# Query norm taken out of the queries and put into the exponential's scale, and three stores moved into the attention's block

## The diff under test

The queries leave PSUM multiplied by the gain column alone. Their squares are taken straight from PSUM, and the sums over a head are made with a stationary of 32 columns, head t on partitions 32t to 32t+31. The sums of the prompt's tokens are copied to SBUF and turned by ten PE transposes, so that token rows lie on partitions; the sums of squares of x are brought to the same place by ten matmuls with one moving column. From both, one small tensor (128 partitions, 10 units by 4 heads) gives the norm's factor, with one root and one reciprocal over 40 columns. The factor is used in the attention: as the scale column of the exponential, and, with a minus sign, for the bias from the maximum. `INV`, the four wide reciprocals and multiplications, and the roots between them are gone. The split of chunk 9 now stands ahead of the take of the last query, and the third and fourth `moving_lo` ahead of the third split of weights. The Exp function is called once at the block's end on ACT. The stores of keys, values and window are issued by SP inside `_attend`, which also waits for them.

```diff
-def _attend(nc, g, units, scale, room, turned_last=None):
+def _attend(nc, g, units, scale, room, turned_last=None, keep=()):
...
-                if x.sink is None:
+                if x.scales is not None:
+                    last = dve.tensor_tensor(nm, mx, x.scales[1], ALU.mult)
+                elif x.sink is None:
                     last = dve.tensor_scalar(nm, mx, -scale, None, ALU.mult)
...
-                        last = act.activation(probs(u)[0:r, q, 0:x.W], src, ACT.Exp, bias=stat(u, 1)[0:r, q:q + 1], scale=scale,
+                        last = act.activation(probs(u)[0:r, q, 0:x.W], src, ACT.Exp, bias=stat(u, 1)[0:r, q:q + 1],
+                                              scale=scale if x.scales is None else x.scales[0][:, q:q + 1],
...
+        if keep:
+            @block.sync
+            def _(sp):
+                for dst, src in keep:
+                    g.store(sp, dst, src)
+                sp.wait_ge(g.stored.sem, g.stored.at(g.stores[0]))
...
                 def ready(c):
                     pe.wait_ge(w_split.sem, w_split.at(c + 1))
                     pe.wait_ge(free.sem, free.at(c - 1))
+                    if c >= 6:
+                        pe.wait_ge(qsquared.sem, qsquared.at(c - 5))
...
-                g.sum_squares(pe, 5)
+                    for n in range(2):
+                        last = pe.matmul(PS[32 * t:32 * t + 32, 6 + n, :], g.ONES128[:, 0:32], QSQ[t % 2][:, n * 512:(n + 1) * 512], start=True, stop=True)
+                    last.then_inc(qsummed.sem, 1)
+                def sum_samples():
+                    for t in range(HEADS):
+                        last = pe.matmul(PS[32 * t:32 * t + 32, 2, 0:S], g.ONES128[:, 0:32], QSS[:, t, :], start=True, stop=True)
+                def mean_tokens():
+                    for j in range(NBLK + 2):
+                        last = pe.matmul(PS[:, 2, S + j:S + j + 1], block, g.ONES[:, 0:1], start=True, stop=True)
+                def turn_sums():
+                    for j in range(NBLK + 2):
+                        last = pe.transpose(PS[:, 3 + j // 4, (j % 4) * P:(j % 4 + 1) * P], block, g.IDENT[:, :])
...
                 query_chunk(7)
                 sum_queries(2)
                 value_chunk(8)
+                sum_queries(3)
+                sum_samples()
+                mean_tokens()
                 value_chunk(9)
-                sum_queries(3)
                 value_chunk(10)
+                turn_sums()
                 value_chunk(11)
...
             def _(act):
-                act.activation(INV[:, 0:1024].rearrange("p (a b) -> p a b", b=512), PS[:, 6:8, :], ACT.Sqrt, bias=g.EPSC[:, 0:1])
...
                 square_query(0)
-                act.wait_ge(qnormed.sem, qnormed.at(0) + 1)
-                root_query(0)
                 square_query(1)
-                root_query(1)
                 square_query(2)
-                root_query(2)
                 raise_weights(8)
                 raise_weights(9)
                 square_query(3)
                 raise_weights(10)
-                root_query(3)
+                act.activation(ROWS.rearrange("p (a b) -> p a b", b=512), PS[:, 6:8, :], ACT.Copy)
+                act.activation(SPREAD, ..., ACT.Copy).then_inc(qkept.sem, 1)
                 raise_weights(11)
+                act.activation(VAR, VAR, ACT.Sqrt).then_inc(rooted.sem, 1)
+                act.activation(XMEAN[:, 0:1], g.EPSC[:, 0:1], ACT.Exp)
...
             def _(dve):
                 lower_weights(2)
-                dve.wait_ge(rooted.sem, rooted.at(1))
-                dve.reciprocal(INV, INV).then_inc(dve_own.sem, 1)
                 lower_tile(2)
+                lower_tile(3)
                 take_keys(1)
                 lower_weights(3)
...
                 take_query(1)
-                norm_query(1)
                 take_query(2)
-                norm_query(2)
                 lower_weights(8)
+                lower_weights(9)
                 take_query(3)
-                lower_weights(9)
                 lower_weights(10)
-                norm_query(3)
+                dve.tensor_scalar(XMEAN, PS[:, 2, S:S + NBLK + 2], EPS, EPS * EPS, ALU.mult, ALU.add)
                 lower_weights(11)
+                dve.tensor_tensor(VAR, sums, XMEAN..., ALU.add).then_inc(varied.sem, 1)
+                dve.reciprocal(VAR, VAR).then_inc(dve_own.sem, 1)
+                dve.tensor_scalar(SCALE, VAR, HD_X ** -0.5, None, ALU.mult)
+                dve.tensor_scalar(NEGATIVE, VAR, -HD_X ** -0.5, None, ALU.mult)
...
-    run(keep_memory)
...
-    run(keep_window)
```

More of the change, by code:

```diff
@@ L1396, with __init__ @@
 class Unit:
-    def __init__(self, rows, G, W, keys, scores, outputs, place, bank, first=True, last=True, mask=None, sink=None):
+    def __init__(self, rows, G, W, keys, scores, outputs, place, bank, first=True, last=True, mask=None, sink=None, scales=None):
         self.rows, self.G, self.W, self.keys, self.scores, self.outputs, self.place = rows, G, W, keys, scores, outputs, place
-        self.bank, self.first, self.last, self.mask, self.sink = bank, first, last, mask, sink
+        self.bank, self.first, self.last, self.mask, self.sink, self.scales = bank, first, last, mask, sink, scales
 def _memory_early(g, io, l):
@@ L1523, in value_chunk @@
                         pe.wait_ge(free.sem, free.at(7))
+                        pe.wait_ge(qsquared.sem, qsquared.at(3))
                     hi, lo = (b[c % 2][:, 0:1024].rearrange("p (k n) -> p k n", n=512) for b in (g.WHI, g.WLO))
@@ L1533, in sum_queries @@
                     pe.wait_ge(qsquared.sem, qsquared.at(t + 1))
[L1534 to L1538, removed]
-                g.sum_squares(pe, 5)
+                    for n in range(2):
[4 more added lines that the diff above has]
+                        last = pe.matmul(PS[32 * t:32 * t + 32, 2, 0:S], g.ONES128[:, 0:32], QSS[:, t, :], start=True, stop=True)
+                    last.then_inc(qsummed.sem, 1)
+                def mean_tokens():
+                    pe.wait_ge(spread.sem, spread.at(1))
+                    for j in range(NBLK + 2):
+                        block = g.ACC[:, j * P:(j + 1) * P] if j < NBLK else XS[:, j - NBLK].rearrange("p a b -> p (a b)")
+                        last = pe.matmul(PS[:, 2, S + j:S + j + 1], block, g.ONES[:, 0:1], start=True, stop=True)
+                    last.then_inc(meaned.sem, 1)
+                def turn_sums():
+                    pe.wait_ge(qkept.sem, qkept.at(1))
+                    pe.wait_ge(free.sem, free.at(8))
+                    for j in range(NBLK + 2):
+                        block = ROWS[:, j * P:(j + 1) * P] if j < NBLK else SPREAD[:, j - NBLK].rearrange("p a b -> p (a b)")
+                        last = pe.transpose(PS[:, 3 + j // 4, (j % 4) * P:(j % 4 + 1) * P], block, g.IDENT[:, :])
+                    last.then_inc(qturned.sem, 1)
                 for c in range(4):
@@ L1572, in square_query @@
                     act.wait_ge(free.sem, free.at(4 + t + 1))
[L1573 to L1583, removed]
+                    if t >= 2:
+                        act.wait_ge(qsummed.sem, qsummed.at(t - 1))
+                    b = 3 * (t % 2)
+                    act.activation(QSQ[t % 2][:, 0:768].rearrange("p (a b) -> p a b", b=384), PS[:, b:b + 2, 0:384], ACT.Square)
+                    act.activation(QSQ[t % 2][:, 768:SEQ], PS[:, b + 2, 0:256], ACT.Square)
+                    act.activation(QSS[:, t, :], PS[:, b + 2, 256:320], ACT.Square).then_inc(qsquared.sem, 1)
                 raise_weights(1)
@@ L1630, in take_query @@
                     for ps, a, m, rows in g.pieces(3 * (t % 2)):
-                        last = dve.tensor_tensor(g.cut(R, 4 + t, a, m, rows), ps, INV[:, a:a + m].rearrange("p (r b) -> p r b", r=rows) if rows > 1 else INV[:, a:a + m], ALU.mult)
+                        last = dve.tensor_scalar(g.cut(R, 4 + t, a, m, rows), ps, COL[:, 9:10], None, ALU.mult)
                     last.then_inc(free.sem, 1)
-                def norm_query(t):
-                    dve.wait_ge(qrooted.sem, qrooted.at(3 * t + 3))
-                    dve.reciprocal(QROOT, QROOT).then_inc(dve_own.sem, 1)
-                    dve.wait_ge(dve_own.sem, dve_own.next())
-                    dve.scalar_tensor_tensor(R[:, 4 + t, :], R[:, 4 + t, :], COL[:, 9:10], QROOT, ALU.mult, ALU.mult).then_inc(qnormed.sem, 1)
                 lower_weights(1)
@@ L1643, in _ @@
                 lower_weights(2)
-                dve.wait_ge(rooted.sem, rooted.at(1))
-                dve.reciprocal(INV, INV).then_inc(dve_own.sem, 1)
-                dve_own.next()
                 lower_tile(2)
+                lower_tile(3)
                 take_keys(1)
                 lower_weights(3)
-                for t in range(3, KT):
+                for t in range(4, KT):
                     lower_tile(t)
@@ L1722, in place @@
             return act.activation(STAGE[bt], PS[:, bank, :], ACT.Copy)
```

(2 more changed lines are left out.)

72 lines of the change are left out of this document (36 added, 36 removed).

## What the kernel has to compute

```python
def _mem_kv(mem, w_kv, kn_g):
    k, v = jnp.split(mem @ w_kv, 2, axis=-1)
    return _rms_norm(k.reshape(B, N_MEM, H_X, HD_X), kn_g), v.reshape(B, N_MEM, H_X, HD_X)

def _mem_attend(h, mk, mv, w_q, qn_g, w_o):
    q = _rms_norm((h @ w_q).reshape(B, L, H_X, HD_X), qn_g)
    s = jnp.einsum('blhd,bmhd->bhlm', q, mk) * (HD_X ** -0.5)
    p = jax.nn.softmax(s, axis=-1)
    o = jnp.einsum('bhlm,bmhd->blhd', p, mv)
    return o.reshape(B, L, H_X * HD_X) @ w_o

# in each layer
h = _rms_norm(x, norm_mem_g)
mk, mv = _mem_kv(mem, ...) if prompt else (st['mem_k'][l], st['mem_v'][l])
x = x + _mem_attend(h, mk, mv, ...)
```

## Baseline

| | us |
|---|---|
| median of three runs | 3503.75 (3501.15 to 3505.41) |
| the profiled execution, its own time | 3503.83 |
| its span, first to last instruction | 3501.9 |
| PE busy in the span | 3114.9 |
| mean granted PE clock, share of full speed | 0.919 |

### Its profile

One profiled execution on the slowest core, in us unless ns is written; L12 is line 12 of the kernel. 1 busy time (PEld: TensorE's weight loads), 2 busy tenths in 40 slices (PEclk: granted clock), 3 DMA queues, 4 the chain that ended last, 5 costly groups with the idle time before them and its releaser, 6 DMA issues. The chain is left out here.

```text
span 3501.9 us, 44117 instructions
## 1 busy us (share of the span) xinstructions
PE 3114.9 (89%) x18087; PEld 2958.4 (84%) x18087; DVE 1693.7 (48%) x1804; ACT 577.2 (16%) x918; POOL 1166.2 (33%) x609
## 2 busy tenths in 40 slices
PE   7988678789999999998978788679878999999999
PEld 6987478679999999997977678449757999999999
DVE  4153455546626345254056535654654743626444
ACT  3111112142000000002122221251233100000000
POOL 3231133013434344433246433103203334434343
PEclk9999689899999999999965689789989999999999
DMA  3111031301111111113100121012131111111112
GB/s 118 43 37 25 23 99 48 127 28 54 37 48 46 42 48 36 48 36 106 36 7 14 37 61 37 1 32 93 48 115 52 41 44 47 43 47 42 42 48 77
DMA packets 274511, 176.43 MB, mean 50 GB/s; under 512 B 15134, under 2 KB 261278, under 8 KB 274398
## 3 DMA queue, kind: packets, MB, share of 16 engines
q1 hardware_dynamic: 274398, 174.84, 16.4%
HBM read 158.56 MB, written 16.27 MB: 50 GB/s over the span
## 5 line engine op out<-in xcount | busy, mean ns | idle before, releaser
L327 PE MATMUL psum<-moving_hi,w_hi 128*128 128x384 f32 (+1 forms) x3888 | 1284.6, 330 | 87.4 <-DVE moving_lo L384 36.5
L329 PE MATMUL psum<-moving_hi,w_lo 128*128 128x384 f32 (+1 forms) x3888 | 1278.8, 329 | 0.0
L328 PE MATMUL psum<-moving_lo,w_hi 128*128 128x384 f32 (+1 forms) x3888 | 1278.7, 329 | 0.0
L289 POOL TENSOR_TENSOR w_hi<-w_raw,one 128x1024 fp32r<-128x1024 f32 (+2 forms) x236 | 406.8, 1724 | 1999.8 <-PE psum L329 1390.5
L327 PEld LDWEIGHTS psum<-moving_hi,w_hi 128*128 128x128 f32 x3888 | 739.3, 190 | 92.5 <-issue 82.1
L328 PEld LDWEIGHTS psum<-moving_lo,w_hi 128*128 128x128 f32 x3888 | 739.3, 190 | 0.5 <-issue 0.5
L329 PEld LDWEIGHTS psum<-moving_hi,w_lo 128*128 128x128 f32 x3888 | 738.7, 190 | 0.0
L294 POOL TENSOR_TENSOR w_lo<-w_raw,w_hi 128x1024 fp32r<-128x1024 f32 (+2 forms) x236 | 574.9, 2436 | 18.5
L368 DVE TENSOR_TENSOR residual<-psum,residual 128x768 f32 x192 | 130.0, 719 | 492.7 <-PE psum L329 492.0
L327 PE MATMUL psum<-hidden_hi,w_hi 128*128 128x384 f32 (+1 forms) x1056 | 344.6, 326 | 3.1 <-DVE hidden_lo L1875 3.1
L329 PE MATMUL psum<-hidden_hi,w_lo 128*128 128x384 f32 (+1 forms) x1056 | 345.1, 327 | 0.0
(11 more groups left out here) (293 smaller groups left out, 3182.7 us busy)
## 6 DMA issues: line engine op xcount, KB each, us to landing
w_raw<-in_ffn_w_gate SPq DMA_DIRECT2D x44, 512.0 KB, 3.8
w_raw<-in_ffn_w_up SPq DMA_DIRECT2D x44, 512.0 KB, 3.8
w_raw<-in_ffn_w_down SPq DMA_DIRECT2D x48, 384.0 KB, 3.1
w_raw<-in_od_w_in SPq DMA_DIRECT2D x22, 512.0 KB, 3.8
w_raw<-in_ev_w_in SPq DMA_DIRECT2D x20, 512.0 KB, 3.8
w_raw<-in_mem_w_kv SPq DMA_DIRECT2D x16, 512.0 KB, 3.6
work_h<-in_cache_mem_kT SPq DMA_DIRECT2D x4, 2048.0 KB, 12.9
work_h<-in_cache_mem_v SPq DMA_DIRECT2D x4, 2048.0 KB, 17.7
```

What stands on the lines that cost most here:

```text
L289: nc.gpsimd.tensor_tensor(hi, raw, ONE.to_broadcast([P, kt * P]), ALU.mult).then_inc(own.sem, 1)
L327: pe.matmul(out, sh, mh, start=(k == 0), stop=False)
L328: pe.matmul(out, sh, ml, start=False, stop=False)
L329: return pe.matmul(out, sl, mh, start=False, stop=(k == kt - 1))
```

## A guess before measuring

Bound: the chain of chunk 7's end, chunk 8's split, 8 MB of caches, output weights, POOL. 2 x 23.4 + 2 x 4.7 + 9.4 = 65.6 us off 3503.83 gives 3438; range 3429 to 3447.

## Measured

Run time went down by 1.8%.

The changed kernel takes 3438.83 us in the median (3438.09 to 3442.82), against 3502.45 for the kernel before in the same comparison: a ratio of 0.9822, with a 95% interval of 0.9805 to 0.9839. The prediction was 3438. The profiled execution took 3438.71 us.

The account below looks back on a forecast made before the run.

Parts of the forecast that it names:

- The front: Start of the memory block: chunk 4 begins 9.2 us sooner and chunk 7 ends 9.5 sooner, POOL being late next.
- slow price: POOL's split of chunk 4: first half 2.84 us beside DVE's `lower_tile`, against 1.89 alone; the slow one was assumed.
- The caches' start: SP's first cache issue follows chunk 7's end, at 640.75 instead of 662.79, 22.0 us sooner.
- The stream: Cache loads up to the output weights: without chunk 10's 0.52 MB, 1.45 us shorter (bounds 0 and 1.45).
- The value side: Block's end: chunk 11's work and the values' copy end at 666.2, 4.8 us before POOL's last split.
- The column scale: Attention's exponentials on ACT: at most 0.03 us more each, 1.2 us over a layer's 40, hidden.
- The attention: Memory attention: length as before (54.8 us), ACT's added work hidden.
- signs of being wrong: Values' copy after POOL's split, SP waiting for a split when chunk 7 ends, or a longer attention.
- The stores: Changes of blocks: SP's stores hide in the attention's block, saving 4.7 us twice and 9.4 after the windowed attention.
- of the front, of the stream and of a dear exponential: Rivals: front gives nothing, 3457 (0.07); stream doesn't move, 3485 (0.02); column scale makes exponentials dear, 3511 or more (0.02).
- The value side as the last: Rival at the block's end: low clock uses up the slack, some 4 us more per layer, 3446; chance 0.08.
- More is gained: Rival: faster POOL split (2 us) and output products finding the clock up (2 us), both layers, 3430; chance 0.06.

Follow-up runs that it names:

- reciprocal_later: Kernel before, with DVE's reciprocal of the roots moved behind the third and fourth key copies, one `lower_tile` ahead of the third weight split: 3485.84 us, 0.9953.
- split_first: Kernel before, with the split of chunk 8 put ahead of the norm of query 6 on ACT and DVE: 3478.87 us, 0.9934.
- late_caches: Changed kernel, with SP waiting for the end of chunk 8 instead of chunk 7 before the first cache: 3443.49 us, 0.9833.
- plain_scale: Changed kernel, with a constant scale in the memory attention's exponential and bias, the norm's scales made but not applied: 3435.99 us, 0.9811.
- both_orders: Kernel before, with both order changes (reciprocal of the roots later, chunk 8's split ahead of query 6's norm), old arithmetic and stores: 3466.40 us, 0.9896.
- weights_first: Changed kernel, with chunk 11's weights and the first output weights issued ahead of all four caches: 3426.01 us, 0.9774.
- both_later: Changed kernel, with those two loads ahead of all caches, ten mean matmuls before chunk 4, second caches issued in the attention's block: 3409.44 us, 0.9733.

## Review

### Why the prediction was right

**The front** was right. I had 9.2 us for chunk 4 and 9.5 for chunk 7's end; they are 9.12 and 9.34. POOL was late next, as forecast, and its split kept the slow price (2.84 and 3.27) beside `moving_lo`, at 4.25 for two. `reciprocal_later` shows the cause of 7.05 of the 9.12 us: the place of the reciprocal on DVE, not its arithmetic. The other 2.07 are those of PE's sums, which left: chunk 0's keys are taken 9.78 us after the layer's start instead of 11.85, as the forecast's 2.0 had it; in `reciprocal_later`, which keeps the sums, it is still 11.85. One slip of wording in the forecast: with the engines free of each other the time would be some 4 us lower, and the sum of the gains higher, not lower.

**The caches' start** was right: 21.99 for 22.0. `split_first` shows that the split behind the norm held SP (12.56 of it), `late_caches` that the end follows the start one to one.

**The stream** was nearly right in sum, off in its parts, and the sum owes that to luck: the two layers missed to opposite sides. From the first issue to POOL's end it was to lose 1.45 us for chunk 10; it lost 0.47 in layer 0 (31.68 to 31.21) and 1.73 in layer 1 (31.78 to 30.05). Why layer 0 lost less stays open.

**The value side** was right on the side, wrong on the size: it was to end 4.8 us ahead of POOL and ended 9.3 ahead. I had carried over the old 26.9 us from the first issue to the copy, less 1.45 for chunk 10. It took 21.9: chunk 11 came to ACT 15.1 after the issue instead of 16.9, and its products ran in 3.01 us at full clock instead of 5.49.

**The column scale** was mis-sized: at most 0.03 us an exponential forecast, 0.09 measured, 3.6 us of ACT in a layer instead of 1.2. The rows had 0.11 us for a pass over 1088 columns, and I scaled that down with the columns, but it is a price of the instruction. It cost the end nothing, as the step had it.

**The attention** took 55.20 us in layer 0 instead of 54.73, and 54.86 in layer 1 instead of 54.66. So one of the signs of being wrong that I had named, a longer attention, did appear, at 0.5 and 0.2 us. In layer 0 `plain_scale` clears the column; the pause ahead is 11.01 us instead of 6.5, and the granted clock 0.95 instead of 0.97. In layer 1 the column's 0.3 us covers the difference.

**The stores** were right: 4.7 and 4.9 for 4.7, 9.4 for 9.4. The sum of 65.6 us stands against 64.8 in the stages that the change touches.

Of the rivals, those of the front, of the stream and of a dear exponential fell to the rows above. The value side as the last became true in `split_first` and `both_orders`, with the old arithmetic. "More is gained" showed in one half, and in one layer: POOL's split was no faster, but layer 1's output product, 3.36 us after the attention instead of 8.05, found the clock higher. Its first 20 us before and after:

```profile
2651.57:2671.57 20.00, 20.00 (x104) 20.00 (x105) 10.80 (x10) 3.76 (x4) 5.66 (x5) 0.85 0.14 40
```
```profile
2587.82:2607.82 20.00, 20.00 (x112) 20.00 (x112) 11.04 (x11) 3.76 (x4) 5.97 (x6) 0.91 0.14 40
```

Its first result is taken 1.23 us sooner after the block's start, in layer 0 (granted 0.86) only 0.25. That lies behind the layer's time and outside my sum.

### What to carry to other kernels

When a wait goes, ask in the same lists what is late next. Here two changes of order gave 33 of 46 us, and then a norm on DVE became the limit, which the smaller arithmetic removed. A transfer that ends a block can be overtaken: of the 8 MB ahead of the awaited 256 KB, none was needed before the attention's last two units. But a load that moves up in a list brings its own wait along: put ahead of all caches, two small loads held the first of them for 7.6 us.

What is hidden under a stream is not free once the stream is shortened. Ten small matmuls cost nothing in the change, and 3.8 us a layer after its end had been freed.

### What the runs showed of the hardware

- SP is held while it issues. The issue of the fourth 2 MB load took 8.78 us in `weights_first` (8.85 in the change, 0.37 to 0.51 for the first), and the block waits for SP's list: the attention began 4.6 us after the copy of the values there.
- A copy of 128x256 on DVE, SBUF to SBUF, took 2.17 us in the change while POOL split weights, and 0.29 at the head of the block, in `both_later`, with POOL idle:

```profile
591.79 2.17 DVE L1675 COPY constants<-work_r 128x256 f32<-128x256 f32 x1
```
```profile
566.72 0.29 DVE L1662 COPY constants<-work_r 128x256 f32<-128x256 f32 x1 [0.50 <-PEq L515]
```

The Trainium skill (SBUF — State Buffer, "SBUF: two separate sides") says that a GpSimd operation and a DVE operation in a two-port mode, as an fp32 copy from SBUF to SBUF is, exclude each other for a whole instruction. These rows agree: the long copy ended 0.15 us after POOL's operation.

- Matmuls of one column, 2.3 us in all, left PE at a granted 0.61 over the next 4.4 us, mostly the lower of its two levels (1.2 GHz), although PE was busy without a break; with other matmuls ahead it had 1.00. After a pause of 11 us layer 0's attention ran 1.9 us longer than after one of 1.65 (granted 0.95 instead of 1.00).
